# One kernel, five edits: numbers from a corner, a split end, a joined opening order, a narrower diagonal and eleven slots for gathered pairs

### Which function is being tuned?

```python
s1, i1 = lax.top_k(scores[..., 0, :], PEER_TOPK)      # 16 of 128
s2, i2 = lax.top_k(scores[..., 1, :], PEER_TOPK)
cand = (s1[..., :, None] + s2[..., None, :]).reshape(..., 256)
top, pos = lax.top_k(cand, PEER_TOPK)
eidx = jnp.take_along_axis(cidx, pos, axis=-1)        # i1 * 128 + i2
gate = jax.nn.softmax(top, axis=-1)
a = gelu(einsum('btd,bthkd->bthk', h2, u_table[eidx]))
out = x2 + einsum('bthk,bthkd->btd', gate * a, v_table[eidx])
```

### What does the change do?

- `DEEP` 8 to 11: slots 8 and 9 in `room_b`, slot 10 in the first half of `room_e`. The ninth gather waits for all four query products in place of the first summed unit; a wait for a summed unit comes from the twelfth on.
- Round 0: the first eight numbers are made from the 8x8 corner of sums (`cand_corner`) right after the first eight of each key set; the rest of both top lists, the 256 sums and numbers 8 to 15 follow. The third `key_scores` waits for `shifted` instead of `numbered`.
- End: the last two units are gathered as u rows and v rows of 4 KB apart, with row numbers of their own. TensorE sums the two halves of the columns in two banks, 256 columns a product, and each half is added and stored by itself.
- Opening: x pieces 2 and 3 are loaded ahead of the second key tile, key tiles 2 and 3 in one load; the second key tile follows six chunks behind (`LAG`) and is rounded after chunk 5. The product with `x_sum` stands behind the first query product.
- `diag` has 64 columns.

```diff
@@ -45,7 +45,9 @@
 UNITS = ROUNDS * TOPK
-DEEP = 8
+DEEP = 11
+EARLY = 8
+LAST = 2
 DIAGS = 8
@@ -79,6 +81,7 @@
 PIECE_OF = (0, 1, 2, 2, 3, 3, 4, 4)
+LAG = 6
 PASSES = ((0, 0), (0, 1), (1, 0))
@@ -180,6 +183,7 @@
     cand_row = cand_a[:, 0:TOPK * TOPK]
+    cand_corner = cand_a[:, TOPK * TOPK:TOPK * TOPK + EARLY * EARLY]
     cand = cand_row.rearrange("p (a b) -> p a b", a=TOPK)
@@ -187,7 +191,7 @@
     q = room_d[:, 2 * T:].rearrange("p (j n) -> p j n", n=MLA_QK)
-    qnT, diag = sb("qnT", [P, PAIRS, P]), sb("diag", [P, 2, P])
+    qnT, diag = sb("qnT", [P, PAIRS, P]), sb("diag", [P, 2, OWN])
     with ExitStack() as alias:
@@ -206,6 +210,7 @@
     chosen = sb("chosen", [P, UNITS], U32)
+    last_rows, last_f = sb("last_rows", [P, 2 * LAST], U32), sb("last_f", [P, 2 * LAST])
     gate, dots, gelu = (region_b[:, k:k + UNITS] for k in range(6 * HALF, 6 * HALF + 3 * UNITS, UNITS))
@@ -217,7 +222,10 @@
-        return ring[(ITEM["da0"] + k // 2) % RING][:, (k % 2) * 2 * D:(k % 2 + 1) * 2 * D]
+        if k == 10:
+            return room_e[:, 0:2 * D]
+        room = room_b if k >= 8 else ring[(ITEM["da0"] + k // 2) % RING]
+        return room[:, (k % 2) * 2 * D:(k % 2 + 1) * 2 * D]
@@ -229,7 +237,7 @@
     w_in = [sem(f"w_in{r}") for r in range(RING)]
-    x_in, ka_in = [sem(f"x_in{c}") for c in range(len(X_PIECES))], [sem(f"ka_in{k}") for k in range(1, 4)]
+    x_in, ka_in = [sem(f"x_in{c}") for c in range(len(X_PIECES))], [sem("ka_in1")] + [sem("ka_in23")] * 2
     half_in, half_hi, half_lo = [sem(f"half_in{k}") for k in range(2)], sem("half_hi"), sem("half_lo")
@@ -267,9 +275,10 @@
     shifted, pick_exp, numbered, gated = (sem(n) for n in ("shifted", "pick_exp", "numbered", "gated"))
-    best_numbered = sem("best_numbered")
+    best_numbered, last_numbered, last_v_in = sem("best_numbered"), sem("last_numbered"), [sem(f"last_v_in{n}") for n in range(LAST)]
     rows_in = [sem(f"rows_in{r}") for r in range(DEEP)]
     dotted, gelued, weighed, summed, finished = (sem(n) for n in ("dotted", "gelued", "weighed", "summed", "finished"))
+    half_summed = sem("half_summed")
     dve_inner, act_inner = sem("dve_inner"), sem("act_inner")
@@ -304,6 +313,7 @@
     SCORE_BANKS = (6, 3, 6, 3)
+    SUM_BANKS = (7, 4)
@@ -349,14 +359,14 @@
             load_x(1)
+            load_x(2)
+            load_x(3)
             load_keys(D, 2 * D, ka_in[0])
-            for n in range(2, len(X_PIECES)):
-                load_x(n)
+            load_x(4)
             sp.dma_start(hoT[:], dram["x_ownT"][:, :, :]).then_inc(own_in, 16)
...
             sp.dma_start(relb[0:BUCKETS, :], dram["rel_bias"][:, :]).then_inc(rel_in, 16)
-            for k in range(2, 4):
-                load_keys(k * D, (k + 1) * D, ka_in[k - 1])
+            load_keys(2 * D, 4 * D, ka_in[1])
             for n, (name, width) in enumerate(STREAM):
@@ -390,9 +400,11 @@
-            sp.wait_ge(finished, 1)
-            sp.dma_start(out[:, :], merged).then_inc(stored, 16)
-            sp.wait_ge(stored, 16)
+            for half in range(2):
+                cols = slice(half * 256, (half + 1) * 256)
+                sp.wait_ge(finished, half + 1)
+                sp.dma_start(out[:, cols], merged[:, cols]).then_inc(stored, 16)
+            sp.wait_ge(stored, 32)
@@ -422,14 +434,27 @@
                     pool.wait_ge(best_numbered, 1)
-                elif i == 1 or i == TOPK // 2 or (i % TOPK == 0 and i):
+                elif i == 1 or i == EARLY or (i % TOPK == 0 and i):
                     pool.wait_ge(numbered, 1 if i == 1 else i // TOPK + 2)
+                if i == 8:
+                    pool.wait_ge(pq_mm, ROUNDS)
                 if i >= DEEP:
                     pool.wait_ge(summed, i - DEEP + 1)
-                nc.gpsimd.indirect_dma_start(
-                    pair_rows(i % DEEP), None, dram["experts"][:, :],
-                    bass.IndirectOffsetOnAxis(ap=chosen[:, i:i + 1], axis=0)
-                ).then_inc(rows_in[i % DEEP], 16)
+                if i < UNITS - LAST:
+                    nc.gpsimd.indirect_dma_start(
+                        pair_rows(i % DEEP), None, dram["experts"][:, :],
+                        bass.IndirectOffsetOnAxis(ap=chosen[:, i:i + 1], axis=0)
+                    ).then_inc(rows_in[i % DEEP], 16)
+                else:
+                    n = i - (UNITS - LAST)
+                    pool.wait_ge(last_numbered, 2)
+                    for table, landed_rows in enumerate((rows_in[i % DEEP], last_v_in[n])):
+                        nc.gpsimd.indirect_dma_start(
+                            expert_rows(table, i % DEEP), None, dram["experts"].rearrange("n (t d) -> (n t) d", t=2),
+                            bass.IndirectOffsetOnAxis(ap=last_rows[:, table * LAST + n:table * LAST + n + 1], axis=0)
+                        ).then_inc(landed_rows, 16)
@@ -477,7 +502,7 @@
-                for step in range(DC + 3):
+                for step in range(DC + LAG):
                     if step < DC:
@@ -490,7 +515,7 @@
                             last.then_inc(k_mm, 1)
-                    c = step - 3
+                    c = step - LAG
                     if c >= 0:
@@ -547,7 +572,7 @@
                     dest, part = bank[6 + a % 2][:, b * P:(b + 1) * P], logits[:, a % 4, b * P:(b + 1) * P]
-                    last = (mm(dest, part, diag[:, a % 2, :], start=True, stop=True) if a < DA_TILES
+                    last = (mm(dest[:, 0:OWN], part, diag[:, a % 2, :], start=True, stop=True) if a < DA_TILES
                             else nc.tensor.transpose(dest, part, ident))
@@ -564,13 +589,13 @@
             key_product(3)
-            pe.wait_ge(x_summed, 1)
-            mm(bank[0], ones[:], x_sum[:], start=True, stop=True).then_inc(sum_mm, 1)
             pe.wait_ge(own_normed, DC)
...
+            pe.wait_ge(x_summed, 1)
+            mm(bank[0], ones[:], x_sum[:], start=True, stop=True).then_inc(sum_mm, 1)
             pe.wait_ge(gained, 1)
@@ -792,7 +817,7 @@
                 if k == 2:
-                    pe.wait_ge(numbered, 1)
+                    pe.wait_ge(shifted, 1)
                 elif k == 3:
@@ -835,10 +860,15 @@
                 pe.wait_ge(rows_in[i % DEEP], 16 * (i // DEEP + 1))
-                for g in range(2):
-                    last = mm(bank[7][g * OWN:(g + 1) * OWN, :], weighted_eye[:, i % DIAGS, :],
-                              expert_rows(1, i % DEEP)[:, g * HALF:(g + 1) * HALF], start=(i == 0),
-                              stop=(i == UNITS - 1))
+                if i >= UNITS - LAST:
+                    pe.wait_ge(last_v_in[i - (UNITS - LAST)], 16)
+                for half in range(2):
+                    for g in range(2):
+                        at = g * HALF + half * 256
+                        last = mm(bank[SUM_BANKS[half]][g * OWN:(g + 1) * OWN, 0:256], weighted_eye[:, i % DIAGS, :],
+                                  expert_rows(1, i % DEEP)[:, at:at + 256], start=(i == 0), stop=(i == UNITS - 1))
+                    if half == 0 and i == UNITS - 1:
+                        last.then_inc(half_summed, 1)
                 last.then_inc(summed, 1)
@@ -908,7 +938,7 @@
                     half_of_first(1, w_hi)
-                if c == 1:
+                if c == LAG - 1:
                     weights_hi(1)
@@ -1149,7 +1179,7 @@
                 chain(v.tensor_tensor(rtotal[:, a:a + 1], rtotal[:, a:a + 1], sign[:], ALU.mult))
-                v.tensor_scalar(diag[:, a % 2, :], twin, rtotal[:, a:a + 1], None, ALU.mult).then_inc(diagonal, 1)
+                v.tensor_scalar(diag[:, a % 2, :], twin[:, 0:OWN], rtotal[:, a:a + 1], None, ALU.mult).then_inc(diagonal, 1)
@@ -1363,17 +1393,18 @@
-            def numbers_of(k, a, b):
-                part, both = slice(a, b), [P, 2, b - a, TOPK]
-                chain.add(v.tensor_scalar(half_i[:, 0, k, part], pos[:, k, part], 4, None, ALU.logical_shift_right))
-                chain(v.tensor_scalar(half_i[:, 1, k, part], pos[:, k, part], TOPK - 1, None, ALU.bitwise_and))
+            def numbers_of(k, a, b, bits, side):
+                part, both = slice(a, b), [P, 2, b - a, side]
+                chain.add(v.tensor_scalar(half_i[:, 0, k, part], pos[:, k, part], bits, None, ALU.logical_shift_right))
+                chain(v.tensor_scalar(half_i[:, 1, k, part], pos[:, k, part], side - 1, None, ALU.bitwise_and))
                 chain(v.tensor_copy(half_f[:, :, k, part], half_i[:, :, k, part]))
-                chain(v.tensor_tensor(hit[:, :, part], half_f[:, :, k, part].unsqueeze(3).to_broadcast(both),
-                                      iota.unsqueeze(1).unsqueeze(1).to_broadcast(both), ALU.is_equal))
-                chain(v.tensor_tensor(hit[:, :, part], hit[:, :, part],
-                                      top_f[:, 2 * k:2 * k + 2].unsqueeze(2).to_broadcast(both), ALU.mult))
-                chain(v.tensor_reduce(pick[:, 0:2, k, part], hit[:, :, part], AX_X, ALU.add))
+                found = hit[:, :, part, 0:side]
```

(37 more changed lines are left out.)

### What did one profiled run look like?

One profiled execution on the slowest core, in us unless ns is written; L12 is line 12 of the kernel. 1 busy time (PEld: TensorE's weight loads), 2 busy tenths in 40 slices (PEclk: granted clock), 3 DMA queues, 4 the chain that ended last, 5 costly groups with the idle time before them and its releaser, 6 DMA issues.

```text
span 434.2 us, 4377 instructions; the slowest of 8 cores (428.0 to 434.2 us)
## 1 busy us (share of the span) xinstructions
PE 332.1 (76%) x1550; PEld 162.4 (37%) x1550; DVE 208.8 (48%) x449; ACT 145.6 (34%) x331; POOL 81.8 (19%) x89
## 2 busy tenths in 40 slices
PE   1599999999999999999976652855266666666665
PEld 0477676777555477666643210200010101010100
DVE  2518433231687760012278699546953443434343
ACT  3533543443559652150211424311421212121211
POOL 0099000000000000000015060523052323232200
PEclk9999999999999999989997896755585555555556
DMA  7993899947392796999928999999999999999993
GB/s 164 275 345 136 276 286 279 386 160 285 117 338 127 254 328 242 341 337 297 326 106 254 309 337 344 345 341 341 346 338 309 343 343 348 341 346 340 335 330 126
DMA packets 15960, 125.06 MB, mean 288 GB/s; under 512 B 1823, under 2 KB 1951, under 8 KB 4292
## 3 DMA queue, kind: packets, MB, share of 16 engines
q0 software_dynamic: 9504, 68.16, 46.7%
q1 hardware_dynamic: 5996, 55.39, 37.7%
q10 hardware_dynamic: 440, 1.24, 1.0%
HBM read 124.52 MB, written 0.27 MB: 287 GB/s over the span
## 4 chain that ended last, share of the span: by engine, by line
PE 52%; DMA 29%; DVE 11%; issue 3%; ACT 3%; SPq 1%; POOL 0%; POOLq 0%; DVEq 0%; ACTq 0%
DMA ring<-in_experts,chosen 26%; PE wide_bank L443 15%; PE wide_bank L463 12%; PE wide_bank L839 4%; DVE region_c L1436 4%; PE wide_bank L688 3%; PE wide_bank L470 3%; PE wide_bank L478 3%; DMA ring<-in_xT 3%; PE wide_bank L514 2%; PE wide_bank L696 2%; PE wide_bank L536 1%; PE wide_bank L550 1%; PE wide_bank L534 1%; PE wide_bank L529 1%
## 5 line engine op out<-in xcount | busy, mean ns | idle before, releaser
L839 PE MATMUL wide_bank<-ring,region_c 128*64 128x512 f32 x256 | 111.3, 983 | 76.4 <-ACT region_c L849 75.8
L1436 DVE CUSTOM_DVE_ANT_0 region_c<-ring,wide_bank 128x1024 f32<-128x1024 f32 x64 | 78.1, 1221 | 82.5 <-DMA ring<-in_experts,chosen 80.8
L429 POOL DMA_INDIRECT ring<-in_experts,chosen x64 | 60.2, 940 | 304.6 <-DVE chosen L1397 177.6
L839 PEld LDWEIGHTS wide_bank<-ring,region_c 128*64 128x64 f32 x256 | 19.3, 194 | 167.2 <-ACT region_c L849 157.1
L1088 ACT ACTIVATE region_b<-region_b,small 128x1 f32<-128x1 f32 x64 | 18.8, 293 | 135.3 <-DVE region_b L1436 134.6
L463 PE MATMUL wide_bank<-x_part,w_part 128*128 128x512 f32 x216 | 51.9, 396 | 0.0
L463 PEld LDWEIGHTS wide_bank<-x_part,w_part 128*128 128x128 f32 x216 | 39.9, 188 | 10.8 <-issue 2.8
L1104 DVE TENSOR_TENSOR w_part<-ring,w_part 128x1024 fp32r<-128x1024 f32 x10 | 12.7, 1266 | 44.8 <-ACT w_part L849 44.8
L478 PE MATMUL wide_bank<-x_part,w_part 128*128 128x512 f32 x48 | 14.6, 465 | 14.4 <-ACT x_part L849 14.4
L443 PE MATMUL wide_bank<-ring,hoT 128*64 128x256 f32 x192 | 21.9, 381 | 0.0
L877 ACT ACTIVATE room_a<-wide_bank 128x512 f32<-128x512 f32 x18 | 10.7, 594 | 28.2 <-PE wide_bank L463 16.8
(11 more groups left out here) (249 smaller groups left out, 400.8 us busy)
## 6 DMA issues: line engine op xcount, KB each, us to landing
ring<-in_w SPq DMA_DIRECT2D x14, 2048.0 KB, 13.7
ring<-in_w SPq DMA_DIRECT2D x2, 1536.0 KB, 11.9
ring<-in_w SPq DMA_DIRECT2D x2, 1152.0 KB, 9.7
ring<-in_xtok SPq DMA_DIRECT2D x1, 2048.0 KB, 10.1
region_a<-in_w SPq DMA_DIRECT2D x1, 2048.0 KB, 10.3
room_e<-in_w SPq DMA_DIRECT2D x1, 2048.0 KB, 15.8
room_b<-in_w SPq DMA_DIRECT2D x1, 2048.0 KB, 21.7
ring<-in_w SPq DMA_DIRECT2D x3, 512.0 KB, 11.1
```

The source lines that it names most:

```text
L429: nc.gpsimd.indirect_dma_start(pair_rows(i % DEEP), None, dram["experts"][:, :], bass.IndirectOffsetOnAxis(ap=chosen[:, i:i + 1], axis=0)) ...
L839: last = mm(bank[7][g * OWN:(g + 1) * OWN, :], weighted_eye[:, i % DIAGS, :], expert_rows(1, i % DEEP)[:, g * HALF:(g + 1) * HALF], start= ...
L1436: v.tensor_tensor_reduce(product, expert_rows(0, i % DEEP), h2_rows, 1.0, 0.0, ALU.mult, ALU.add, dots[:, i:i + 1]).then_inc(dotted, 1)
```

### How long did it take before?

| | us |
|---|---|
| median of 3 runs (434.63 to 435.64) | 435.15 |
| the profiled execution | 436.27 |
| span of its slowest core, 7 | 434.2 |
| TensorE busy in the span | 332.1 |
| VectorE | 208.8 |
| ScalarE | 145.6 |
| GpSimd | 81.8 |

### What happened to the run time?

The kernel now needs 0.79% less time.

| | before | after |
|---|---|---|
| median of 9 runs each, us | 434.63 (433.94 to 435.64) | 431.61 (430.58 to 432.99) |
| ratio | | 0.9921 (0.9907 to 0.9936) |
| profiled execution, us | 436.27 | 430.88 |

The change is 3.4 us faster by the ratio; 4.6 was forecast. The value lies in the range. One term of the sum, the opening, did not come. Executions in which one die ran over 1% longer at a lower clock are left out of every ratio and median here.

The account below looks back on a forecast made before the run. The prediction took matmuls, then from 221 us gathers at 342 GB/s, as the bound. It summed 2.3 + 1.5 + 0.6 + 0.2 = 4.6 us off 436.27 to 431.7 profiled, forecasting a median of 430.5, range 428.0 to 433.4.

Parts of the forecast that it names:

- What bounds the kernel: From 221 us on, 64 gathers bound it, the DMA engines 0.99 busy at 342 GB/s; before that, TensorE's matmuls.
- Corner numbers: Start of the gathers: second gather issued 2.9 us earlier, closing the 0 GB/s gap, worth 2.3 us.
- the 0.37: Gather stage: share of a neighbour pair's 685 GB/s lost when one core stalls, making the 2.9 us worth 2.1.
- Eleven slots: Gather queue: 0 us by itself, worth 0 to 3.4 us only as what keeps the corner's gain.
- Split end: Last two pairs: 1.2 us from u landing earlier plus 0.27 from halved addition, sum 1.5, bounds 0.3 to 1.9.
- Narrow diagonal: 16 products move 64 columns instead of 128: 0.2 us gained, bounds 0 and 2.0.
- Opening: First key products end at 27.8 us, 1.2 earlier; 0.6 us of it kept, bounds 0 and 1.2.
- The cap: After the opening: TensorE waits for the qa1 weights, landing at 54.0 us, and keeps 0.6 of 1.2 us.
- A: Rival for the whole change: nothing shared, nothing waits, 6.0 to 7.8 us faster, about 428.8; chance 0.17.
- B: Rival at the gathers: gather 1 early but its data not, or 4 KB rows spoil the end; 432.7 us, chance 0.17.
- C: Rival, slower: ten gathers in flight lower the rate itself; at 330 GB/s 437.7 us; chance 0.10.
- D: Rival, no change: rate falls to near 334 GB/s, or gains and losses cancel; 435 us, chance 0.06.

Follow-up runs that it names:

- corner_ring: The kernel before with the corner numbers and eleven slots alone, end and opening as before: ratio 0.9934, 2.9 us faster.
- ring_only: The kernel before with eleven slots instead of eight and nothing else: ratio 1.0005 to before.
- corner_8: The kernel before with the corner numbers alone, keeping the old eight slots: ratio 1.0002 to before.
- pairs_only: The changed kernel with second key tile ahead of x piece 2, LAG 3 and sum of squares ahead of qa0: ratio 0.9897 to before, 4.5 us faster.
- pairs_again: The pairs_only kernel run once more, beside the changed kernel on one chip: ratio 0.9916 to before, 3.6 us faster, median 430.43.
- pairs_sum: The changed kernel with the old load order and LAG 3, the x_sum product kept behind qa0: ratio 0.9911 to before, 3.9 us faster.
- keys_first: The changed kernel with the second key tile ahead of x piece 2 again, LAG 6 kept: ratio 0.9923 to before, 3.3 us faster, median 430.68.
- lag3: The changed kernel with LAG 3 instead of 6, new order of loads and sum of squares kept: ratio 0.9982 to before, 0.8 us faster.
- after_again: The changed kernel, unaltered, run once more on one chip with pairs_again: ratio 0.9964 to before, 1.6 us faster, median 432.22.

### Why was the prediction right or wrong, point by point?

**What bounds the kernel: right.** The steady rate stayed 342 GB/s; the gains of the gather stage were made at its two ends.

**Corner numbers: right in the start and in the size; the sharing is not shown.** Forecast 2.9 us earlier; the gap went from 5.31 to 2.48, that is 2.83. What it brings was put at 2.1 to 2.3 by two neighbours sharing one stream; corner_ring gave 2.9, with an interval from 2.0 to 3.7. In 2 us windows over the 48 us behind the first gather, what is missing from 342 GB/s sums up to 7.2 us on core 7 before and 5.1 after, 2.1 less. That agrees with sharing, on one core. The reading under the 0.37 doesn't hold as it stands: core 6 moved 434 GB/s at 231 to 233 us, but core 7 was at 0 at 227 to 228, and each core's times count from its own first instruction, so that the rows don't show that the two stretches were one. What the rows do show is that a core can go far above 342. Core 3 of the changed kernel (columns as above):
```profile
219.00:221.00 2.00, 1.46 (x3) 1.00 1.01 410
221.00:223.00 2.00, 1.73 (x2) 1.00 0.98 385
223.00:225.00 2.00, 1.46 (x3) 1.00 1.01 418
225.00:227.00 2.00, 0.44 (x1) 1.00 1.04 377
```
Its neighbour issues its first gather at 219.25 by its own times. Whether it stood idle meanwhile isn't shown, and with 2.0 to 3.7 measured, neither the shared 2.1 nor the unshared 2.9 is ruled out. The Trainium skill (HBM Reference, Specifications (TRN2)) has a pair of cores share the bandwidth: one core streaming alone gets well above its half, about 425. The 377 to 418 would agree with a core alone. The page's 358 for each of two at work is above the 342 measured here, and the measured rate is the one that the sum went by.

**Eleven slots: right.** By itself 0, but the keeper of the corner's gain, worth 0 to 3.4; ring_only gave 0, and the slots' worth beside the corner is 2.9 (corner_8 to corner_ring). Part of the cause the prediction did not have: in corner_8 the ninth gather comes 23.3 us behind the first on four cores and 28.0 to 29.0 on the four with ScalarE's pause. It took 248.96 for it from core 7, one of the four with the pause in before, without seeing that the others are earlier.

**Split end: right.** 2.0 for 1.5, with bounds from 1.3 to 2.8. The sum had no term for the store: behind the last addition 2.2 us are left for 2.5, with half the bytes in the last store. The remaining 0.2 is inside the measurement's bounds.

**Narrow diagonal: right, by its rows.** In order of time, core 7, against the earlier trace rows:
```profile
148.34 2.00 PE L575 MATMUL wide_bank<-diag,logits 128*128 128x64 f32 x16
```
Sixteen records take 2.00 for 2.05: 0.1 for all, for 0.2 forecast, too little for a run to tell. One step of the working is wrong: the 107 ns that it takes from the Trainium skill (TensorE: Matmul & The Clock Gate, LDWEIGHTS) would give, against 128 ns a record, 32 x 21 ns, an estimate of 0.7 us, and not 0.1. The 0.1 is what the one-column row gives, and what came.

**Opening: wrong, and this is the step that failed.** Forecast 0.6 faster; measured 0.3 slower by itself, with no change inside the bounds, and 1.1 slower in the medians beside the other parts. The working said that the last piece of x would be copied at 19.71 as before and that the last 31 products would take 7.4 us. On core 7 the copy came at 20.26; over 12 late cores each, with the new order (LAG 6) and in pairs_only, pairs_again and pairs_sum, it comes 0.25 us later with the new order. The other error was taking 0.239 us a product: that holds at a clock of 1.00 only. In the three profiles of the new order with LAG 6, six of the twelve late cores fall to 0.50 here, and their 31 products take 8.8 to 10.1 us instead of 7.3. In the nine profiles of the old order none of 72 cores does, although TensorE stands idle for 3.5 to 6.6 us on the late cores there, behind its first five products. The cap was seen right: core 2, which had no fall and ended the keys at 27.79, waits for its query weights until 54.16 (0.97 on the weight load):
```profile
42.66 3.67 PE L468 MATMUL wide_bank<-ring,hoT 128*64 128x256 f32 x32 [0.61 <-DVE hoT L1228]
...
54.16 3.22 PEld L468 LDWEIGHTS wide_bank<-ring,hoT 128*64 128x64 f32 x32 [0.97 <-DMA ring<-in_w]
```
The same rows show a second cap, which was not foreseen: VectorE's `hoT`. The products with `qa1` begin at 53.5 to 54.3 on the six late cores without a fall, at 54.6 to 55.6 on the six with one. So half clock takes back what the early products gave; the mean of the 12 is 54.5, that of the 36 late cores of the old order 54.6.

**What stays open.** Half clock in the opening explains why the 0.6 did not come, and not the microsecond that is lost. In the profiled executions the late cores of the new order issue their first gather at 219.08 in the mean (12 cores), those of pairs_only, pairs_again and pairs_sum at 219.35: no loss. The loss is in the scatter of the other runs. Of the later core of each two, 14 of 60 have a span over 429.0 us with the changed kernel, 3 of 44 without the opening (with pairs_sum and keys_first 5 of 84), and the slowest of eight is the time. The late weights and second clock fall of lag3 would look like that, but no profile caught the changed kernel in it, and two kernels of the old order show it too. That the order of the loads costs is shown at LAG 3 (lag3 against pairs_sum, 3.1 us, the load order alone between them). At LAG 6 the medians say 1.0, and keys_first beside after_again 1.8 by the ratio, but keys_first is level with the changed kernel's first ratio. By which wait it costs is not shown at LAG 6.

**The rivals.** A, no sharing and no caps: its 2.9 for the corner came, and the changed kernel without the new load order measured 3.3 to 4.5 us faster, between the forecast's 4.0 and A's 4.8 without the opening; the opening and the diagonal spoke against it. B and C did not happen: data came early, and the rate stayed 342 with eleven slots, so nothing near D's 334 either.

### What carries over to other kernels?

Two edits that are each worth nothing can be worth 3 us together: if an earlier start only empties a queue earlier, the queue must be made deeper, and a kernel in which half of the cores gain is no faster. A load order that serves the first matmuls earlier but leaves TensorE idle ahead of a long block can lose what the early ones gave, when the block then runs at half clock. Where the slowest of eight cores is the time, compare the spread of the runs, and not one profile; and before reading one core's rate against its neighbour's, ask whether their times count from the same moment.

### What did the hardware show that was not expected?

- TensorE's granted clock fell to 0.50 after idle times of 2.02 to 3.10 us in the opening (six cores of the new order at LAG 6) and of 2.12, 2.17 and 2.45 us near 120 us (corner_ring, lag3, corner_8, one core each), and not after idle times of 2.82 and 2.91 us in the opening or of 2.11 near 120 (lag3). With the old order it stayed at 1.00 after 3.5 to 6.6 us of idle time behind the first five products. In the opening 31 products then take 8.8 to 10.1 us for 7.3.
- In each of the 14 profiles ScalarE has a wait put down to remote, near 230 us, on all four cores of one die and none of the other; in the changed kernel it is 7.2 to 7.6 us against 3.1.
- The die changes from profile to profile: cores 4 to 7 in the changed kernel, 0 to 3 in corner_8.
